# Merge and residual of a decoder step: the decode rows first, tile 0's merge groups inside their product, tile 7 last

## The chip, the cores and the metric

The kernel runs on one core of one Trainium2 chip. The metric is the device time of one execution in microseconds, less is better. A profile of one execution stands beside the times.

## The reference, cut to what matters

One decoder layer is applied to 1024 prompt tokens and to 8 decode tokens that share the weights (D_MODEL 1024, two kinds of attention, 32 experts of which each token takes two, a per-layer embedding). The stage of this document is `merge_out`, the norm behind it, and the router's logits.

```python
def project_in(x, g_mix, w_in):
    u = rmsnorm(x, g_mix)
    z = u @ w_in                       # q, k, v of both attentions and the gates ga, gb
    ...
def merge_out(x, oa, ob, ga, gb, w_oa, w_ob, w_out):
    ya = oa.reshape(*lead, H_G * HEAD_DIM) @ w_oa
    yb = ob.reshape(*lead, B_W) @ w_ob
    return x + (jax.nn.sigmoid(ga) * ya + jax.nn.sigmoid(gb) * yb) @ w_out
...
def hier_moe(u, w_rg, b_rg, w_re, b_re, w_up, w_gate, w_down):
    g_logit = (x @ w_rg) + b_rg        # 4 groups of experts, the best one is taken
    e_logit = (x @ w_re) + b_re        # 8 experts in it, the best two are taken
    ...
def channel_and_ple(x, p, g_moe, ..., g_ple, w_pg, w_pp):
    x = x + hier_moe(rmsnorm(x, g_moe), w_rg, b_rg, w_re, b_re, w_up, w_gate, w_down)
    gate = jax.nn.sigmoid(rmsnorm(x, g_ple) @ w_pg)
    return x + gate * (p @ w_pp)

def reference(...):                    # the same layer for both request groups
    oa = combine_groups([dilated_prompt(...) for g, (win, dil) in enumerate(DIL_PAIRS)])
    ob = sb_prompt(qb, kb, vb, b_sb[i])
    xp = merge_out(xp, oa, ob, ga, gb, w_oa[i], w_ob[i], w_out[i])
    xp = channel_and_ple(xp, p_prompt[i], *ffn_w)
    ...
    xs = merge_out(xs, oa, ob, ga, gb, w_oa[i], w_ob[i], w_out[i])
    xs = channel_and_ple(xs, p_sample[i], *ffn_w)
    y_prompt = rmsnorm(xp, g_final)
    y_sample = rmsnorm(xs, g_final)
```

All matrices are 32-bit floats. Rows of prompt and decode form 9 tiles: tiles 0 to 7 have 128 prompt rows, tile 8 (`QT`) the 8 decode rows; `TT` is 9, `NT` is 1032, `P` is 128, `KD` is 8 (1024 / 128).

## The kernel before, in words

The program is a chain of stages, each a block of its own, with all engines meeting between two blocks: norm and projection, decode attention, stick-breaking attention and gates, dilated attention, then `merge_and_residual` (908 to 1092 us of the profile), the routing, the experts and the finish. Only `merge_and_residual` is touched.

Every product is made of three (`products`, L96 to L98): a 32-bit operand is split into a high part (rounded to fp32r, by ScalarE's Copy) and a low part (the rest, by VectorE's subtraction), and TensorE adds high by low, low by high and high by high.

The stage does this. The transposed outputs `oaT` of the dilated attention are multiplied with w_oa (`m_wh`, `m_wl`) in *merge groups*. A group j covers some token columns (a slice of one to three tiles) and q of the 8 blocks of model columns, chosen so that q times the slice's width fits a bank of 512. SyncE loads three pieces for it, the gates ga and gb and the product yb (`load_gates`, one of three slots); ScalarE takes the sigmoid of both gates (`opened`); VectorE makes gb times yb, ga times TensorE's result and their sum (`gated`); ScalarE rounds the sum to its high part `mTh` (`high`), VectorE makes the low part `mTl` (`low`). TensorE's product of a group needs one of two banks, so group j waits for `gated(j - 2)`.

Before, the slices are tile 0 (2 groups), tiles 1 and 2 (4), tiles 3 to 5 (8) and tiles 6, 7 and 8 (8 of 264 columns). Tile 0's groups are computed at the opening, the others inside the *turns*: turn t multiplies the merged rows of tile t with w_out (8 steps k, in each step 6 matmuls of 512 columns), and behind the steps k that the table `PLACES` lists for t it computes one more group. w_out itself is split into `wh` and `wl` in 8 pieces during the opening and turn 0 (`load_out`, `high_out`, `low_out`; four raw pieces at a time), and turn 0 waits for each piece.

Behind turn t VectorE adds the residual x (`added`), ScalarE squares and sums (`square`) and stores the row as h_kept, VectorE and ScalarE make the inverse root (`norm_mean`, `norm_root`, `normed`), TensorE turns the normed row (`turn`, in two halves behind k = 5 and k = 7 of the next turn), VectorE copies it (`turned`), and TensorE multiplies it with the router's weights (`logits`, behind k = 1 of the turn after), and VectorE adds the bias (`biased`).

Each engine takes its own list strictly in the order of the program text, which is written out by hand in this stage. SyncE's list loads w_oa, the first gates and w_out, x of tile 0, the small router weights, then, once all eight pieces of w_out are split, g_moe (whose place overlays a raw piece), x of tiles 1 and 2, and then the gates of later groups, each as a slot comes free. In a turn ScalarE's list has the sigmoid of group j + 1 ahead of the high part of group j.

## Time and profile before

| | |
|---|---|
| median of 3 runs | 1906.78 us (1900.28 to 1906.87) |
| the profiled execution's own time | 1905.32 us |
| its span | 1903.7 us |
| TensorE busy (PE) | 1723.7 us, 91% |
| VectorE busy (DVE) | 1151.8 us, 61% |
| ScalarE busy (ACT) | 989.1 us, 52% |
| GpSimd busy (POOL) | 190.5 us, 10% |
| mean granted TensorE clock | 0.956 of full |

How it is read: times are microseconds from the start of the span. A row in order of time gives start, duration, engine, line of the kernel, operation, output <- inputs, shape, count, and in brackets how long the engine had been idle and what released it. PE is TensorE's matmuls, DVE VectorE, ACT ScalarE, SPq SyncE's DMA queue. The ends of matmuls are modelled, so the distance from one start to the next is the firmer figure. Tiles are named without their buffer number: `r_near` and `u` hold the gate slots and the x tiles, `m_ya` the banks of the merge groups, `r_acc` the result of a turn, `r_lg` the logits, `r_tp` the turned rows.

### The profile page before, as it was taken

What the parts mean: (1) busy time and instruction counts of PE and PEld (TensorE: products, weight loads), DVE (VectorE), ACT (ScalarE), POOL (GpSimd) and SP (SyncE); (2) the same over time, 40 slices, a digit from 0 to 9 for tenths busy, and PEclk for the clock granted to TensorE, in tenths of its full rate; (3) what the DMA queues carried; (4) which work ended last, traced back from release to release, by engine and by line L of the source; (5) the groups of instructions that cost most, each with busy time, mean ns of one, the idle gap of its engine ahead of it and who ended that gap; (6) DMA issues with size and microseconds to landing.
All of it is one profiled execution on the core that took longest, in us unless ns stands there. A gap on an engine that the chain in (4) does not pass through costs nothing. (4 is left out here: it accounts for less than half of the span.)

```text
span 1903.7 us, 27428 instructions
## 1 busy us (share of the span) xinstructions
PE 1723.7 (91%) x9880; PEld 1469.2 (77%) x9880; DVE 1151.8 (61%) x1466; ACT 989.1 (52%) x1439; POOL 190.5 (10%) x292
## 2 busy tenths in 40 slices
PE   6999999979899998988599877999999999996597
PEld 5999999978777776666488655888888888884485
DVE  5111222144388886332565366999999999995585
ACT  4221111111388884445443045877877778774354
POOL 1000111030000000300000021111111111101100
PEclk9999999989999999899699988999999999998799
DMA  6443455454352104321764158999999999993631
GB/s 188 128 134 112 130 170 162 130 172 157 111 190 78 57 34 131 114 76 59 257 205 143 66 202 306 376 380 377 372 386 376 378 380 378 381 380 136 248 135 68
DMA packets 163499, 393.31 MB, mean 207 GB/s; under 512 B 21475, under 2 KB 105043, under 8 KB 142932
## 3 DMA queue, kind: packets, MB, share of 16 engines
q1 hardware_dynamic: 125444, 312.35, 46.2%
q10 hardware_dynamic: 22544, 43.80, 6.3%
q0 software_dynamic: 15424, 36.00, 5.8%
q8 instruction: 55, 0.90, 0.2%
q14 instruction: 32, 0.26, 0.0%
HBM read 335.84 MB, written 80.58 MB: 219 GB/s over the span
## 5 line engine op out<-in xcount | busy, mean ns | idle before, releaser
L2627 DVE TENSOR_TENSOR x_wgl<-x_wg,x_wgh 128x2048 fp32r<-128x2048 f32 x66 | 148.3, 2289 | 37.7 <-ACT x_wgh L2564 20.0
L2627 DVE TENSOR_TENSOR x_wul<-x_wu,x_wuh 128x2048 fp32r<-128x2048 f32 x66 | 148.3, 2289 | 18.7 <-ACT x_wuh L2564 18.7
L96 PE MATMUL p_acc<-uh,p_wl 128*128 128x344 f32 x480 | 156.9, 327 | 0.8 <-DVE ul L431 0.8
L2649 DVE TENSOR_TENSOR x_wdl<-u,x_wdh 128x1024 fp32r<-128x1024 f32 x128 | 148.2, 1220 | 10.3 <-ACT x_wdh L2570 10.3
L97 PE MATMUL p_acc<-ul,p_wh 128*128 128x344 f32 x480 | 153.7, 320 | 0.0
L98 PE MATMUL p_acc<-uh,p_wh 128*128 128x344 f32 x480 | 153.6, 320 | 0.0
L462 DVE COPY u<-p_turn 128x512 f32<-128x512 f32 x40 | 25.8, 687 | 185.3 <-PE p_turn L283 185.3
L2570 ACT ACTIVATE x_wdh<-u 128x1024 fp32r<-128x1024 f32 x128 | 124.9, 1059 | 0.0
L389 ACT ACTIVATE p_zc<-p_acc 128x344 f32<-128x344 f32 x60 | 27.3, 458 | 178.7 <-PE p_acc L98 171.0
L2564 ACT ACTIVATE x_wgh<-x_wg 128x2048 fp32r<-128x2048 f32 x64 | 119.0, 1916 | 0.0
L2564 ACT ACTIVATE x_wuh<-x_wu 128x2048 fp32r<-128x2048 f32 x64 | 118.6, 1907 | 0.0
L96 PE MATMUL x_G<-x_wgh,x_xl 128*128 128x512 f32 x256 | 102.9, 402 | 6.1 <-DVE x_xl L2621 6.1
L96 PE MATMUL x_Y<-x_wdh,x_hl 128*128 128x512 f32 x256 | 103.7, 405 | 3.8 <-DVE x_hl L2644 3.8
L96 PE MATMUL x_U<-x_wuh,x_xl 128*128 128x512 f32 x256 | 103.4, 404 | 0.0
L98 PE MATMUL x_G<-x_wgh,x_xh 128*128 128x512 f32 x256 | 102.8, 402 | 0.0
L97 PE MATMUL x_G<-x_wgl,x_xh 128*128 128x512 f32 x256 | 102.2, 399 | 0.0
L98 PE MATMUL x_U<-x_wuh,x_xh 128*128 128x512 f32 x256 | 101.2, 395 | 0.0
L97 PE MATMUL x_U<-x_wul,x_xh 128*128 128x512 f32 x256 | 101.0, 394 | 0.0
L98 PE MATMUL x_Y<-x_wdh,x_hh 128*128 128x512 f32 x256 | 100.7, 393 | 0.0
L97 PE MATMUL x_Y<-x_wdl,x_hh 128*128 128x512 f32 x256 | 100.5, 393 | 0.0
L96 PEld LDWEIGHTS p_acc<-uh,p_wl 128*128 128x128 f32 x480 | 90.8, 189 | 2.2 <-issue 1.0
L98 PEld LDWEIGHTS p_acc<-uh,p_wh 128*128 128x128 f32 x480 | 90.6, 189 | 0.0
(401 smaller groups left out, 4561.7 us busy)
## 6 DMA issues: line engine op xcount, KB each, us to landing
x_wg<-in_w_gate SPq DMA_DIRECT2D x64, 1024.0 KB, 6.9
x_wu<-in_w_up SPq DMA_DIRECT2D x64, 1024.0 KB, 7.7
u<-in_w_down SPq DMA_DIRECT2D x32, 2048.0 KB, 12.1
zT<-p_zc ACTq DMA_DIRECT2D x30, 516.0 KB, 3.4
p_w<-in_w_in SPq DMA_DIRECT2D x30, 512.0 KB, 5.4
ztok<-u POOLq DMA_DIRECT2D x20, 512.0 KB, 4.6
f_y<-ys POOLq DMA_DIRECT2D x16, 512.0 KB, 5.6
u<-in_x_prompt SPq DMA_DIRECT2D x13, 512.0 KB, 4.6
```

Of the source, the lines that this page charges most:

```text
L96: pe.matmul(out, w_low, m_high, start=first, stop=False)
L97: pe.matmul(out, w_high, m_low, start=False, stop=False)
L98: return pe.matmul(out, w_high, m_high, start=False, stop=last)
L389: act.activation(zc[:, b, s * NS:(s + 1) * NS], acc[b * NSPLIT + s][:, 0:NS], ACT.Copy).then_inc(zc_full, 1)
L462: dve.tensor_copy(zk[:, b, t0:t0 + m, :], tp[n][:, :, :]).then_inc(zk_full, 1)
L2564: act.activation(wh[:, HALVES[half], :], w[:, HALVES[half], :], ACT.Copy).then_inc(full, 1)
L2570: act.activation(wdh[:, k, :], wd[:, b, k, :], ACT.Copy).then_inc(dh_full, 1)
L2627: dve.tensor_tensor(wl[:, s, :], w[:, s, :], wh[:, s, :], ALU.subtract).then_inc(full, 1)
L2649: dve.tensor_tensor(wdl[:, k, :], wd[:, b, k, :], wdh[:, k, :], ALU.subtract).then_inc(dl_full, 1)
```

## The change

The order of the tiles becomes 8, 0, 1, ..., 7: turn 0 is the 8 decode rows, turn t is tile t - 1. The slices become tile 8 (1 group of all 8 blocks, 8 columns), tile 0 (2 groups), tiles 1 and 2 (4), tiles 3 to 5 (8), tiles 6 and 7 (4 groups of 256 columns and two blocks). 22 groups become 19. Only the decode group is computed at the opening; tile 0's two stand behind k = 0 and k = 2 of turn 0. The decode rows' merged values have buffers of their own (`mdh`, `mdl`). The lists of SyncE, ScalarE and VectorE for the opening are interleaved anew, and the gates of group 3 are loaded ahead of the router's small weights, and no longer behind g_moe.

The diff, without the many places where only `rows(t)` became `rows(tile(t))`:

```diff
         KA, RAW, SLOTS_, XT, BANK, RING = 2, 4, 3, 3, 512, 6
-        SLICES = [(0, 1), (1, 3), (3, 6), (6, TT)]
-        GROUPS = []
+        tile = lambda n: QT if n == 0 else n - 1
+        SLICES = [(QT, TT), (0, 1), (1, 3), (3, 6), (6, QT)]
+        GROUPS, first_at = [], lambda a: 0 if a == QT else a + 1
         for a, b in SLICES:
             t0, n = a * P, min(b * P, NT) - a * P
             q = min(KD, BANK // n)
-            GROUPS += [(a, c, q, t0, n) for c in range(0, KD, q)]
-        PLACES = {0: (0, 1, 2, 3), 1: (0, 2, 4, 6), 2: (0, 1, 3, 5), 3: (0, 2, 4), 4: (0, 2, 4), 5: (0, 2)}
+            GROUPS += [(first_at(a), c, q, t0, n) for c in range(0, KD, q)]
+        PLACES = {0: (0, 2), 1: (0, 2, 4, 6), 2: (0, 2, 4, 6), 3: (0, 2, 4, 6), 4: (1, 4), 5: (1, 4)}
...
+        mdh, mdl = (sb(n, [P, KD, DEC], F32R) for n in ("r_mdh", "r_mdl"))
...
-        def merged(t, j):
+        def merged(t, of_decode, j):
...
-            return t[:, c:c + q, at:at + n]
+            return of_decode[:, c:c + q, :] if t0 == SEQ else t[:, c:c + q, at:at + n]
...
             load_gates(0)
             load_out(0)
+            load_gates(1)
             load_out(1)
-            load_gates(1)
+            load_gates(2)
             load_out(2)
             load_out(3)
             sp.wait_ge(ol_full, KA)
             load_x(0)
             for k in range(RAW, KD):
                 load_out(k)
-            load_gates(2)
+            load_gates(3)
...
                 for j in inside[t]:
-                    if j + 1 < len(GROUPS):
+                    if 3 < j + 1 < len(GROUPS):
                         load_gates(j + 1)
...
             for t in range(TT):
-                r, at = rows(t), t % RING * P
+                r, at = rows(tile(t)), tile(t) % RING * P
+                high, low = (mdh, mdl) if tile(t) == QT else (mTh[:, :, at:at + P], mTl[:, :, at:at + P])
...
-                        last = products(pe, acc[t % 2][0:r, cols], mTh[:, k, at:at + r], mTl[:, k, at:at + r],
+                        last = products(pe, acc[t % 2][0:r, cols], high[:, k, 0:r], low[:, k, 0:r],
                                         wh[:, k, cols], wl[:, k, cols], k == 0, k == KD - 1)
...
             opened(0)
             high_out(0)
+            opened(1)
             high_out(1)
-            opened(1)
+            high(0)
             high_out(2)
-            high(0)
+            opened(2)
             high_out(3)
             high(1)
-            for k in range(4, KD):
-                high_out(k)
-            opened(OPENING)
-            for t in range(TT + 1):
+            high_out(4)
+            high_out(5)
+            high(2)
+            high_out(6)
+            high_out(7)
+            opened(3)
+            for t in range(1, TT + 1):
...
             low_out(0)
+            gated(0)
             low_out(1)
-            gated(0)
+            low(0)
             low_out(2)
-            low(0)
             gated(1)
             low_out(3)
             low(1)
-            for k in range(4, KD):
-                low_out(k)
+            low_out(4)
+            gated(2)
+            low_out(5)
+            low(2)
+            low_out(6)
+            low_out(7)
             dve.wait_ge(cleared, 1)
-            for t in range(TT + 2):
+            for t in range(1, TT + 2):
...
```

VectorE's program from the first split of w_out on, before. `r_wl` is the low part of a piece of w_out, `r_mTl` that of a merge group, `m_ya` TensorE's result for a group:

```order
L1996 TENSOR_TENSOR r_wl<-u,r_wh 128x1024 x2
L1983 TENSOR_TENSOR r_near<-r_near 128x512
L1985 TENSOR_TENSOR r_near<-r_near,m_ya 128x512
L1988 TENSOR_TENSOR r_near<-r_near 128x512
L1996 TENSOR_TENSOR r_wl<-u,r_wh 128x1024
L1992 TENSOR_TENSOR r_mTl<-r_near,r_mTh 128x4x128
L1983 TENSOR_TENSOR r_near<-r_near 128x512
L1985 TENSOR_TENSOR r_near<-r_near,m_ya 128x512
L1988 TENSOR_TENSOR r_near<-r_near 128x512
L1996 TENSOR_TENSOR r_wl<-u,r_wh 128x1024
L1992 TENSOR_TENSOR r_mTl<-r_near,r_mTh 128x4x128
L1996 TENSOR_TENSOR r_wl<-u,r_wh 128x1024 x4
```

And the same engine after the change, behind the third split of w_out (three splits and the decode group's rows of 64 columns, with `r_mdl`, stand ahead of it):

```order
L1990 TENSOR_TENSOR r_near<-r_near 128x512
L1992 TENSOR_TENSOR r_near<-r_near,m_ya 128x512
L1995 TENSOR_TENSOR r_near<-r_near 128x512
L2003 TENSOR_TENSOR r_wl<-u,r_wh 128x1024
L1999 TENSOR_TENSOR r_mTl<-r_near,r_mTh 128x4x128
L2003 TENSOR_TENSOR r_wl<-u,r_wh 128x1024
L1990 TENSOR_TENSOR u<-u 128x512
L1992 TENSOR_TENSOR u<-u,m_ya 128x512
L1995 TENSOR_TENSOR u<-u 128x512
L2003 TENSOR_TENSOR r_wl<-u,r_wh 128x1024
L1999 TENSOR_TENSOR r_mTl<-u,r_mTh 128x4x128
L2003 TENSOR_TENSOR r_wl<-u,r_wh 128x1024 x2
```

Before, four splits in a row follow the second group; now the third group's three rows, which want TensorE's result, stand ahead of the last three splits.

SyncE's loads at the stage's beginning, the rows of before with - and those of after with +; the second number of `128x8x8` is the count of blocks, the last the columns of a run:

```order
-L1807 DMA r_near<-gT 128x4x128 x2
-L1807 DMA r_near<-ybT 128x4x128
-L1811 DMA u<-in_w_out 128x1024 x2
...
+L1809 DMA r_near<-gT 128x8x8 x2
+L1809 DMA r_near<-ybT 128x8x8
+L1813 DMA u<-in_w_out 128x1024
+L1809 DMA r_near<-gT 128x4x128 x2
+L1809 DMA r_near<-ybT 128x4x128
+L1813 DMA u<-in_w_out 128x1024
+L1809 DMA u<-gT 128x4x128 x2
```

The first gate loads have runs of 8 columns instead of 128, and three sets of gates are asked for ahead of the third piece of w_out, instead of two.

TensorE's end of the stage, before:

```order
L96 MATMUL r_acc<-r_wh,r_mTl 8x512
L97 MATMUL r_acc<-r_wl,r_mTh 8x512
L98 MATMUL r_acc<-r_wh,r_mTh 8x512
L1871 MATMUL r_tp<-ident,u 128x128 x4
L1881 MATMUL r_lg<-r_wr,u 128x36 x8
L1871 MATMUL r_tp<-ident,u 128x8 x8
L1881 MATMUL r_lg<-r_wr,u 8x36 x8
```

and after:

```order
L96 MATMUL r_acc<-r_wh,r_mTl 128x512
L97 MATMUL r_acc<-r_wl,r_mTh 128x512
L98 MATMUL r_acc<-r_wh,r_mTh 128x512
L1874 MATMUL r_tp<-ident,u 128x128 x4
L1884 MATMUL r_lg<-r_wr,u 128x36 x8
L1874 MATMUL r_tp<-ident,u 128x128 x8
L1884 MATMUL r_lg<-r_wr,u 128x36 x8
```

The last turning and the last logits have 128 rows now (`128x36`, `128x128`) instead of 8.

## Rows read from the trace of the kernel before

**Rows 1.** Two stretches: us, PE, PEld, DVE, ACT, POOL busy, granted clock, DMA.
```profile
917.00:927.50 10.50, 10.50 (x48) 10.31 (x48) 6.68 (x8) 6.08 (x7) 0.00 (x0) 0.50 0.95 360
...
1088.20:1091.30 3.10, 2.31 (x24) 1.94 (x24) 0.55 (x5) 0.00 (x0) 0.00 (x0) 0.50 0.08 11
```

**Rows 2.** TensorE in order of time, 917 to 962 us (start, us, engine, line, operation).
```profile
917.00 0.47 PE L96 MATMUL m_ya<-m_oh,m_wl 128*128 128x128 f32 x1 [17.82 <-DVE m_ol L2037]
...
927.08 0.41 PE L98 MATMUL m_ya<-m_oh,m_wh 128*128 128x128 f32 x1
...
930.74 0.80 PE L96 MATMUL r_acc<-r_wh,r_mTl 128*128 128x512 f32 x1 [3.25 <-DVE r_mTl L1992]
...
937.21 0.29 PE L96 MATMUL m_ya<-m_oh,m_wl 128*128 128x256 f32 x1
...
938.63 0.40 PE L96 MATMUL r_acc<-r_wh,r_mTl 128*128 128x512 f32 x1
...
940.02 0.28 PE L96 MATMUL m_ya<-m_oh,m_wl 128*128 128x256 f32 x1
...
949.70 0.58 PE L96 MATMUL m_ya<-m_oh,m_wl 128*128 128x256 f32 x1 [6.71 <-DVE r_near L1985]
...
960.50 0.34 PE L96 MATMUL m_ya<-m_oh,m_wl 128*128 128x384 f32 x1
...
961.55 0.39 PE L96 MATMUL r_acc<-r_wh,r_mTl 128*128 128x512 f32 x1
```

**Rows 3.** VectorE in order of time, 927 to 978 us.
```profile
927.53 0.69 DVE L1985 TENSOR_TENSOR r_near<-r_near,m_ya 128x512 f32<-128x512 f32 x1 [1.37 <-PE m_ya L98]
...
928.87 1.22 DVE L1996 TENSOR_TENSOR r_wl<-u,r_wh 128x1024 fp32r<-128x1024 f32 x1
...
930.00 0.69 DVE L1992 TENSOR_TENSOR r_mTl<-r_near,r_mTh 128x512 fp32r<-128x512 f32 x1
...
934.95 1.23 DVE L1996 TENSOR_TENSOR r_wl<-u,r_wh 128x1024 fp32r<-128x1024 f32 x1 [0.86 <-ACT r_wh L1929]
...
948.96 0.68 DVE L1985 TENSOR_TENSOR r_near<-r_near,m_ya 128x512 f32<-128x512 f32 x1
...
952.27 0.68 DVE L1985 TENSOR_TENSOR r_near<-r_near,m_ya 128x512 f32<-128x512 f32 x1
...
963.48 0.56 DVE L1992 TENSOR_TENSOR r_mTl<-r_near,r_mTh 128x384 fp32r<-128x384 f32 x1 [0.53 <-ACT r_mTh L1925]
...
966.40 0.55 DVE L1983 TENSOR_TENSOR r_near<-r_near 128x384 f32<-128x384 f32 x1
...
977.84 1.21 DVE L2002 TENSOR_TENSOR r_near<-r_near,r_acc 128x1024 f32<-128x1024 f32 x1
```

**Rows 4.** SyncE and ScalarE in order of time, 936 to 947 us.
```profile
936.60 0.43 SPq L1837 DMA_DIRECT2D u<-in_g_moe  x1
...
946.14 1.06 ACT L1918 ACTIVATE r_near<-r_near 128x1024 f32<-128x1024 f32 x1 [8.52 <-DMA r_near<-ybT]
```

**Rows 5.** VectorE and TensorE at the stage's end, in order of time.
```profile
1083.94 1.20 DVE L2002 TENSOR_TENSOR u<-u,r_acc 8x1024 f32<-8x1024 f32 x1
...
1088.28 0.59 PE L1871 MATMUL r_tp<-ident,u 8*128 8x8 f32 x4 [2.04 <-DVE u L2018]
...
1090.10 1.13 PE L1881 MATMUL r_lg<-r_wr,u 128*8 128x36 f32 x16 [0.28 <-DVE u L2026]
```

**Rows 6.** TensorE in order of time: logits inside turn 8, and the next stage.
```profile
1072.24 1.87 PE L1881 MATMUL r_lg<-r_wr,u 128*128 128x36 f32 x16
...
1100.19 1.12 PE L2247 MATMUL t_tpp<-ident,u 128*128 128x128 f32 x4 [8.96 <-DMA u<-in_p_sample]
```

**Rows 7.** The instructions on tile r_tp: min/median/max ns, first and last start.
```profile
L2026 DVE COPY u<-r_tp x18: 191/692/693, 975.8 to 1089.9; 128x512 f32<-128x512 f32 x16, 128x32 f32<-128x32 f32 x2
```

**Rows 8.** DMA issues: count, KB each, median us to landing.
```profile
h_kept<-u ACTq DMA_DIRECT2D x5, 512.0 KB, 2.6
...
r_wr<-in_w_rg SPq DMA_DIRECT2D x1, 16.0 KB, 5.0
```

More of the change, by code:

```diff
@@ L1816, in load_x @@
                     sp.wait_ge(h_out[t % XT], 16 * (t // XT))
-                sp.dma_start(xt[t % XT][0:rows(t), :], x_of(t)).then_inc(x_in[t % XT], 16)
+                sp.dma_start(xt[t % XT][0:rows(tile(t)), :], x_of(tile(t))).then_inc(x_in[t % XT], 16)
             for k in range(KA):
@@ L1864, in turn @@
             def turn(v, half):
-                r = rows(v)
+                r = rows(tile(v))
                 if half == 0:
@@ L1874, in logits @@
             def logits(v):
-                r = rows(v)
+                r = rows(tile(v))
                 if v == 0:
@@ L1921, in high @@
                 act.wait_ge(summed, j + 1)
-                first_tile = GROUPS[j][0]
-                if first_tile >= RING:
-                    act.wait_ge(acc_full, SLICES[-1][1] - RING)
-                act.activation(merged(mTh, j), split(part(j, 2), j), ACT.Copy).then_inc(mh_full, 1)
+                if GROUPS[j][3] == RING * P:
+                    act.wait_ge(acc_full, first_at(QT - RING))
+                act.activation(merged(mTh, mdh, j), split(part(j, 2), j), ACT.Copy).then_inc(mh_full, 1)
             def high_out(k):
@@ L1931, in square @@
             def square(t):
-                r = rows(t)
+                r = rows(tile(t))
                 act.wait_ge(h_full, t + 1)
                 act.activation(sq[0:r, :], xt[t % XT][0:r, :], ACT.Square, accum_out=st[0:r, 0, t:t + 1]).then_inc(ssq, 1)
-                act.dma_start(g["h_kept"][t * P:t * P + r, :], xt[t % XT][0:r, :]).then_inc(h_out[t % XT], 16)
+                act.dma_start(g["h_kept"][tile(t) * P:tile(t) * P + r, :], xt[t % XT][0:r, :]).then_inc(h_out[t % XT], 16)
             def norm_root(t):
-                r = rows(t)
+                r = rows(tile(t))
                 act.wait_ge(mean, t + 1)
@@ L1942, in row_out @@
             def row_out(t):
-                r = rows(t)
+                r = rows(tile(t))
                 act.wait_ge(u2_full, t + 1)
-                act.dma_start(g["xs"][t * P:t * P + r, :], u2[0:r, t % 2, :]).then_inc(moved[t % 2], 16)
+                act.dma_start(g["xs"][tile(t) * P:tile(t) * P + r, :], u2[0:r, t % 2, :]).then_inc(moved[t % 2], 16)
             for k in range(KA):
@@ L1991, in low @@
                 dve.wait_ge(mh_full, j + 1)
-                dve.tensor_tensor(merged(mTl, j), split(part(j, 2), j), merged(mTh, j), ALU.subtract).then_inc(ml_full, 1)
+                dve.tensor_tensor(merged(mTl, mdl, j), split(part(j, 2), j), merged(mTh, mdh, j), ALU.subtract).then_inc(ml_full, 1)
             def low_out(k):
@@ L1998, in added @@
             def added(t):
-                r = rows(t)
+                r = rows(tile(t))
                 dve.wait_ge(x_in[t % XT], 16 * (t // XT + 1))
@@ L2004, in norm_mean @@
             def norm_mean(t):
-                r = rows(t)
+                r = rows(tile(t))
                 dve.wait_ge(ssq, t + 1)
@@ L2009, in normed @@
             def normed(t):
-                r = rows(t)
+                r = rows(tile(t))
                 dve.wait_ge(root, t + 1)
@@ L2021, in turned @@
             def turned(v):
-                r = rows(v)
+                r = rows(tile(v))
                 need(dve, lg_full, v)
@@ L2028, in biased @@
             def biased(v):
-                r = rows(v)
+                r = rows(tile(v))
                 dve.wait_ge(lg_full, v + 1)
-                dve.tensor_tensor(logit[0:r, v, :], lg[0:r, 0:NR], br[0:r, :], ALU.add).then_inc(lg_read, 1)
+                dve.tensor_tensor(logit[0:r, tile(v), :], lg[0:r, 0:NR], br[0:r, :], ALU.add).then_inc(lg_read, 1)
             for k in range(KA):
```

## The prediction

> **What bounds the kernel now.** I read the page's busy shares first: TensorE is busy for 91% of the span, so what counts in this stage is where TensorE stands still or runs on half its clock. Then the stretches and TensorE's order of time from 908 to 1092 us, the only stage that the change touches. Four things are to be seen there.
>
> First, the two opening merge groups, 48 matmuls of 128 columns, start every 0.214 us (917.00 to 927.08, 47 steps) at a granted clock of 0.50, the lower of the two levels, 1.2 GHz [rows 1, 2]. Second, TensorE idles 3.25 us until the low half of tile 0's merge exists, and turn 0's product begins at 930.74 [rows 2]. Third, it idles 6.71 us before 949.70: a merge group wants a bank that VectorE has not read, VectorE had stood behind ScalarE, and ScalarE sat 8.52 us until the gates of group 3 landed and went on at 946.14 [rows 2, 4]. Those loads were issued only after the whole split of w_out (VectorE's last piece 934.95 + 1.23 = 936.2) and behind g_moe and two tiles of x; from the last split to ScalarE's start it is 10.0 us [rows 3, 4]. Fourth, the end: after the last product VectorE, ScalarE and TensorE go through add, square, root, scale, turn and logits one behind the other, from 1083.94 on, with the clock at 0.50 again [rows 1, 5]. The next stage waits for that, so any shift at this place is taken to move the whole rest one for one: I see no cover behind it.
>
> **The change part by part.** I follow the new order on the time axis of this trace; up to 917.0 nothing moves.
>
> *The opening.* Two groups of 24 matmuls go, one group of 48 matmuls of 8 columns comes. They save columns, but not weight loads: each still loads 128 columns of m_wh or m_wl. The nearest rows: at full clock 12 matmuls of 256 columns take 1.42 us (937.21 to 938.63), 0.118 each [rows 2], and 16 of 36 columns with a load of 128 take 1.87, 0.117 each [rows 6]. Few columns don't make the pair shorter, so at half clock I take the 0.214 of [rows 2]: 48 x 0.214 = 10.3, TensorE is through at 927.3 as now. Both ends: 0.107 (half of it) and 0.214.
>
> The Trainium skill says, in "TensorE: Matmul & The Clock Gate", section "LDWEIGHTS (loading the stationary operand)", that a load takes its columns divided by 1.2 in ns, 107 ns here; by that the group would take 5.1 us and not 10.3. The trace's own 0.214 at 128 columns does not agree with it, unless load and product added up there. It is rival D, whose price is worked out below from rows.
>
> VectorE then has products of 64 columns. 512 columns take 0.69 and 384 take 0.55 [rows 3], so 0.14 per 128 columns and about 0.2 for 64 (ends 0 and 0.55). Product at 927.5, sum to 928.05, then low_out(1), which stands between (1.13 from row to row, 928.87 to the next), then the low half: turn 0 starts at 929.5 instead of 930.74, **1.2 us earlier**.
>
> *Turn 0* is now the 8 decode rows. Its matmuls still stream 512 columns: six take 1.39 at full clock (938.63 to 940.02) [rows 2], so up to 2.8 at half, and I take 2.7. k=0 ends at 932.2; then tile 0's first group, 24 x 0.214 = 5.15, to 937.4 (the granted clock stayed at 0.50 through the ten microseconds of such matmuls [rows 1], so I don't count on a rise here); then k=1 and k=2, 2.8 at full clock and 5.4 at half, of which I take 4.7, since the first of them starts cold: to 942.1; the second group warm, 24 x 0.118 = 2.8, to 944.9. These 48 matmuls are new work, since the opening did not get shorter. Now the split of w_out hangs on it: VectorE has low_out(5), (6) and (7) behind gated(2), which waits for this second group. From its product (945.2) to low_out(5) 1.34 as now (927.53 to 928.87), then 1.13 for each of the three splits and 0.6 for low(2): the last piece of w_out is split at **950.6**, against 936.2. Turn 0 ends at 952.1.
>
> *Turn 1* (tile 0). The idle stretch before 949.70 comes back here in another form. SP still waits for all of wl before g_moe, x tiles 1 and 2 and then the gates of group 4, and ScalarE has opened(4) ahead of high(3). Group 3's own gates now come earlier, but its high half is queued behind that wait, and so are norm_root(0) and, on VectorE, low(3), normed(0), gated(4) and everything later. Landing: 10.0 us behind the last split now [rows 3, 4]; the four small router loads go ahead of that split, so I take 9 (8 to 10): ScalarE goes on at 959.6. Sigmoid 1.06, high and low 0.6 each: 961.9. The norm chain of turn 0 (before, it stood in no such place) costs 2.4: from 963.48 + 0.56 to 966.40 [rows 3]. Three more rounds of 3.3 (948.96 to 952.27 [rows 3]) or somewhat less, 3.2: 973.9. Two turned copies and TensorE's transposes between them, 0.9: added(1) starts at **974.8**. Now it is 977.84 [rows 3]. So far 3.0 us won. TensorE alone would be there at 970.3: 952.1 + 8 x 1.39 + 4 x 1.42 + 1.4 for turning. It waits some 4 us at its second turn.
>
> *The other turns.* From the second added to the last it is 106.1 us (977.84 to 1083.94, 7 turns, 4 groups of 384 and 8 of 264 columns) [rows 3, 5]. Now the same 7 turns hold 8 groups of 384 (1.05 each, 960.50 to 961.55 [rows 2]) and 4 of 12 matmuls of 256 (1.42): four more of 384, +4.2; +5.7 for the last; less 8 x 0.72 for the 264s (6 x 0.118 x 264/256), -5.8. Together **+4.1**. The last added starts at 1085.0, 1.1 us later.
>
> *The end* has 128 rows instead of 8. Add, square and scale cost the same, as columns set them (1.20 for 8 x 1024, 1.21 for 128 x 1024 [rows 3, 5]). Four transposes took 0.59 for 8 rows and 1.12 for 128 after a long idle [rows 5, 6]: +1.1 for two lots. The copies took 191 ns at least and 692 mostly [rows 7]: +1.0 for two. The 16 logit matmuls took 1.13 with loads of 8 columns [rows 5] and 1.87 with 128 at full clock [rows 6], so up to 3.7 at half; I take 3.3, +2.2. Together **+4.3** (3.0 to 4.7). The store of h_kept is 512 KB now and the block waits for it; it lands after 2.6 [rows 8], some 3 us before the logits: hidden.
>
> *The decode gates' loads.* Three loads of 1024 runs of 32 bytes each stand ahead of w_out on the queue. The only row alike is w_rg, 1024 runs of 16 bytes: 5.0 us to landing, in a queue behind others [rows 8]. A delay of the first pieces of w_out is free as long as VectorE waits for group 0, from the opening at 917.0 to 927.5. I take 0 and keep 3 x 5.0 us as the upper end (rival B).
>
> *Sum:* -3.0 + 4.1 + 4.3 = +5.4 us. The profiled execution took 1905.3 (span 1903.7 and 1.6 around it): **1910.7**. The median of the three runs shown is 1.5 above that execution, so against it the sum would be 1912.2; I stay with the first.
>
> **The rivals.**
> B, slower: the short runs. If the three loads take 5 us each, one behind another, everything behind them comes 15 us later. VectorE wants the second piece of w_out rounded at 928.05; from 917.0 that leaves 11.0 free at most, and high(0) is queued behind this piece on ScalarE, so turn 0 starts 15 - 11 = 4.0 later. That moves everything: 5.4 + 4.0 = +9.4, **1914.7**; each further microsecond per load adds 3. It decides from the point where that piece lands behind about 927. For it speaks the one row of short runs; against it that this row stood behind others' megabyte and more.
> The Trainium skill's "DMA: Bandwidth & Descriptors", Specifications, asks for 512 bytes a run for the full rate. The merge loads had just that (128 columns of 4 bytes), and no row here shows it alone; it makes B likelier than its row does.
>
> C, no stall in turn 1: the gates of group 4 land by 955, TensorE goes through and added(1) starts at 970.3. -7.5 + 4.1 + 4.3 = +0.9, **1906.2**. Against it: 2.3 MB stand between the last split and those gates, and the same loads took 10.0 us.
>
> D, short weight loads: 0.107 per pair, group 0 through at 922.2, turn 0 at 924.5 (VectorE then waits for the second piece of w_out). 5.0 less than the sum: +0.4, **1905.7**. With C as well it would be near 1901, the one way to a faster kernel.
>
> **How the numbers follow.** My own sum 0.50 (own range 1907 to 1914), B 0.20, C 0.15, D 0.10, anything else 0.05. The range goes from 1902 (C and D in part, and a run as low as the lowest shown) to 1917. 0.5%, 9.5 us, is about what a measurement of this kernel can tell from no change: the bounds are 1897.2 and 1916.3. Faster needs C, D and more: 0.04. Slower needs B in its upper half, or my sum with every term at its upper end: 0.12. Same: 0.84.
>
> **What would show it.** Right: group 0 of 48 matmuls spans 10 us; turn 0's first product at 929 to 930; a ScalarE wait of some 8 us for gates in turn 1, ending near 959 to 960; TensorE idle about 4 us before its second turn of turn 1; logits of the last tile over 3 us at half clock. Wrong: group 0 in 5 us (D); ScalarE waiting for w_out or for the first gates beyond 927 (B); no wait over 2 us in turn 1 (C). If the next stage's start moves by another amount than the total, the one-for-one step is wrong.

## The result and the profile after

| | before | changed |
|---|---|---|
| median of 15 executions, us | 1904.3 (1900.28 to 1906.87) | 1912.58 (1908.15 to 1918.47) |
| profiled execution / its span, us | 1905.32 / 1903.7 | 1911.49 / 1909.9 |
| mean granted TensorE clock | 0.956 | 0.956 |

The ratio is 1.0045, with an interval of 1.0036 to 1.0054: the changed kernel is slower by 8.3 us in the medians and by 6.2 in the two profiled executions. The interval is narrow and lies above 1, and the difference is still inside the 0.5% that the prediction called the same. Each experiment below ran beside the kernel before on its own chip; the medians of before in those comparisons were 1904.44, 1905.42 and 1904.9.

The page of the changed kernel, busy time by engine:

```profile
span 1909.9 us, 27489 instructions
PE 1732.1 (91%) x9928; PEld 1475.3 (77%) x9928; DVE 1150.0 (60%) x1454; ACT 987.9 (52%) x1433; POOL 190.9 (10%) x292
```

TensorE's share is what it was; its busy time holds matmuls at half clock, so a stretch at half clock is no idle time and hides in this share. The stage has to be read row by row. TensorE of the changed kernel in order of time (start us, us, engine, line, operation, out<-in, idle time before and what ended it):

```profile
916.24 0.38 PE L96 MATMUL m_ya<-m_oh,m_wl 128*128 128x8 f32 x1 [17.70 <-DVE m_ol L2044]
...
926.29 0.35 PE L98 MATMUL m_ya<-m_oh,m_wh 128*128 128x8 f32 x1
928.49 0.60 PE L96 MATMUL r_acc<-r_wh,r_mdl 128*8 128x512 f32 x1 [1.84 <-DVE r_mdl L1999]
...
931.02 0.31 PE L96 MATMUL m_ya<-m_oh,m_wl 128*128 128x128 f32 x1
...
969.39 0.59 PE L1874 MATMUL r_tp<-ident,u 8*128 8x8 f32 x4 [5.23 <-DVE u L2033]
...
991.09 0.66 PE L1874 MATMUL r_tp<-ident,u 128*128 128x128 f32 x4 [1.69 <-DVE u L2033]
...
1010.99 0.66 PE L1874 MATMUL r_tp<-ident,u 128*128 128x128 f32 x4 [1.70 <-DVE u L2033]
...
1090.81 1.11 PE L1874 MATMUL r_tp<-ident,u 128*128 128x128 f32 x4 [2.28 <-DVE u L2025]
...
1094.68 3.63 PE L1884 MATMUL r_lg<-r_wr,u 128*128 128x36 f32 x16 [0.78 <-DVE u L2033]
```

To be seen: the opening group starts 48 matmuls in 10.05 us with 8 columns each, 0.214 apart, as the 48 of 128 columns did [rows 2]. Turn 0 starts at 928.49. The idle 6.71 us in turn 0 [rows 2] is gone, and three idle stretches stand at the second turning of rows (the one behind k = 7): 5.23 us in turn 1, 1.69 and 1.70 in turns 2 and 3. The kernel before had one such stretch, of 1.59 us in its turn 1. At the end the last logits take 3.63 against 1.13 [rows 5].

Stretches of the changed kernel (us; PE, PEld, DVE, ACT, POOL busy; granted clock; DMA share; GB/s):

```profile
916.20:926.30 10.10, 10.06 (x48) 10.06 (x48) 1.36 (x2) 2.97 (x3) 0.00 (x0) 0.50 0.99 334
928.50:931.30 2.80, 2.80 (x8) 1.23 (x9) 1.76 (x2) 1.79 (x2) 0.00 (x0) 0.50 0.63 168
931.30:946.40 15.10, 14.92 (x90) 8.78 (x90) 10.24 (x12) 6.00 (x7) 0.00 (x0) 1.00 0.51 142
969.90:975.80 5.90, 5.90 (x16) 5.06 (x16) 2.75 (x5) 1.88 (x3) 0.00 (x0) 0.50 0.56 196
1090.80:1098.40 7.60, 5.86 (x24) 4.92 (x24) 1.50 (x4) 0.00 (x0) 0.00 (x0) 0.50 0.17 69
```

The clock came up at 931.3, 2.8 us into turn 0, and was at half again behind the 5.23 us of idleness: turn 2 runs to 975.8 on half of it. ScalarE and VectorE of the changed kernel in order of time:

```profile
915.80 0.31 ACT L1922 ACTIVATE r_near<-r_near 128x128 f32<-128x128 f32 x1
...
954.71 1.06 ACT L1922 ACTIVATE r_near<-r_near 128x1024 f32<-128x1024 f32 x1 [5.43 <-DMA r_near<-ybT]
```

```profile
942.53 2.35 DVE L2003 TENSOR_TENSOR r_wl<-u,r_wh 128x1024 fp32r<-128x1024 f32 x2
...
956.32 0.69 DVE L1999 TENSOR_TENSOR r_mTl<-r_near,r_mTh 128x512 fp32r<-128x512 f32 x1 [5.26 <-ACT r_mTh L1928]
...
970.13 1.21 DVE L2009 TENSOR_TENSOR r_near<-r_near,r_acc 128x1024 f32<-128x1024 f32 x1
...
1086.42 1.21 DVE L2009 TENSOR_TENSOR u<-u,r_acc 128x1024 f32<-128x1024 f32 x1
...
1098.86 0.19 DVE L2314 TENSOR_REDUCE t_gmax<-logit 128x9 f32<-128x36 f32 x1 [0.32 <-PEq L1727]
```

The last of these is the first work of the next stage. In the kernel before it stood here, in VectorE's order of time:

```profile
1091.77 0.19 DVE L2303 TENSOR_REDUCE t_gmax<-logit 128x9 f32<-128x36 f32 x1 [0.32 <-PEq L1727]
```

I cut both stages at the same four marks: the first opening matmul, the second `added`, the last `added`, and the next stage's first reduction. Both openings are counted from their own first matmul, since what lies before differs by 0.76 us without a reason in the change.

| piece | before | changed | difference | predicted |
|---|---|---|---|---|
| opening to second `added` | 977.84 - 917.00 = 60.84 | 970.13 - 916.24 = 53.89 | -6.95 | -3.0 |
| the other seven turns | 1083.94 - 977.84 = 106.10 | 1086.42 - 970.13 = 116.29 | +10.19 | +4.1 |
| the end | 1091.77 - 1083.94 = 7.83 | 1098.86 - 1086.42 = 12.44 | +4.61 | +4.3 |
| stage | 174.77 | 182.62 | +7.85 | +5.4 |

From the reduction to the end of the span it is 1903.7 - 1091.77 = 811.93 before and 1909.9 - 1098.86 = 811.04 after. So 7.85 in the stage, less 0.76 ahead of it and 0.89 behind it, give the 6.2 us of the spans.

### The profile page after: what moved, and what is told of

The parts are those of the page before. It is cut to its first block and busy times, and to the rows that moved or that the text cites. A ratio compares the mean times of both kernels' runs of the same rounds, so it can differ in the third digit from the quotient of the medians.

```text
span 1909.9 us, 27489 instructions
## 1 busy us (share of the span) xinstructions
PE 1732.1 (91%) x9928; PEld 1475.3 (77%) x9928; DVE 1150.0 (60%) x1454; ACT 987.9 (52%) x1433; POOL 190.9 (10%) x292
## 5 line engine op out<-in xcount | busy, mean ns | idle before, releaser
L2660 DVE TENSOR_TENSOR x_wdl<-u,x_wdh 128x1024 fp32r<-128x1024 f32 x128 | 148.2, 1220 | 10.3 <-ACT x_wdh L2581 10.3
```

The lines of the kernel that those rows point to most:

```text
L2660: dve.tensor_tensor(wdl[:, k, :], wd[:, b, k, :], wdh[:, k, :], ALU.subtract).then_inc(dl_full, 1)
```

## The experiments

The four marks are the measure throughout, since the rest of the program moves by itself: the opening started between 912.66 and 920.94 us in the thirteen profiles, whatever was changed behind it, and single executions of the changed kernel lie ten microseconds apart. "Stage" is the time from the first opening matmul to the next stage's reduction. In experiments with added matmuls their results go to a bank from which nothing reads them.

| kernel | opening to first / second `added` | turns 2, 3, 4 | end | stage | time, ratio to before |
|---|---|---|---|---|---|
| before | 41.85 / 60.84 | 18.04, 15.93, 15.95 | 7.83 | 174.77 | |
| changed | 30.65 / 53.89 | 22.27, 19.89, 16.54 | 12.44 | 182.62 | 1912.58, 1.0045 |
| e1_gates4_early | 34.88 / 54.23 | 21.15, 19.88, 16.54 | 11.98 | 181.37 | 1910.67, 1.0031 (1.0020 to 1.0043) |
| e1_again | 31.09 / 50.81 | 21.03, 19.88, 16.54 | 12.44 | 178.29 | 1907.54, 1.0014 (0.9998 to 1.0030) |
| e2_places_0135 | 30.84 / 53.93 | 19.43, 18.83, 16.55 | 12.44 | 178.77 | 1911.08, 1.0038 (1.0025 to 1.0050) |
| e3_warm_turn1 | 31.11 / 54.42 | 19.56, 19.90, 16.53 | 12.43 | 180.44 | 1913.74, 1.0055 (1.0036 to 1.0074) |
| e4_warm_tail | 30.52 / 54.10 | 22.06, 19.89, 16.55 | 9.87 | 180.06 | 1911.58, 1.0034 (1.0020 to 1.0048) |
| e5_warm_opening | 31.50 / 53.82 | 21.10, 19.85, 16.54 | 12.43 | 181.34 | 1913.72, 1.0040 (1.0025 to 1.0054) |
| b1_before_gates_early | 40.40 / 60.77 | 18.04, 15.91, 15.96 | 7.83 | 174.69 | 1906.09, 1.0004 (0.9991 to 1.0017) |
| b2_decode_group_alone | 42.17 / 61.16 | 18.71, 17.98, 25.34 | 7.82 | 185.69 | 1916.72, 1.0056 (1.0039 to 1.0073) |
| c1_before_gates_345 | 38.65 / 59.36 | 18.04, 15.93, 15.96 | 7.83 | 173.30 | 1903.65, 0.9988 (0.9974 to 1.0002) |
| c2_after_all_three | 31.26 / 50.80 | 19.75, 19.68, 16.54 | 9.87 | 174.23 | 1906.51, 1.0008 (0.9992 to 1.0023) |
| c3_before_all | 36.82 / 58.40 | 18.07, 15.91, 15.95 | 7.10 | 171.62 | 1904.82, 1.0001 (0.9988 to 1.0013) |

Turn 5 took 16.55 in the changed order and 15.19 in that of before, the last three turns 13.68 or so in both. (Only b2 has its long turn at 4 and then 13.68.)

### The wait for the gates of group 4

On the changed kernel, SyncE's list:

```diff
             load_gates(3)
+            load_gates(4)
             sp.dma_start(wr[:, :, 0:NG], kp("w_rg")).then_inc(small_in, 16)
...
-                    if 3 < j + 1 < len(GROUPS):
+                    if 4 < j + 1 < len(GROUPS):
```

> The changed kernel with one set of loads moved: the gates of group 4 are asked for right behind those of group 3, ahead of the router's small weights, of g_moe and of x tiles 1 and 2. My theory: the 5.2 us that TensorE stands still at the end of turn 1, and the half clock behind it (69 to 76 us into the 900s, about 3 us lost), come from ScalarE waiting for these gates. Then ScalarE's wait of 5.4 us goes, low(3) comes 4 us earlier, the idle time at turn 1's second turning falls to about 1 us, the clock stays full, and the stage is 7 us shorter (5 to 8). Rival: the stall is VectorE's own four rounds of 3.3 us and the norm chain; then less than 1.5 us is won and the stall stays at 4 us or more.

TensorE of this kernel in order of time, and two stretches of its turn 0:

```profile
970.82 0.41 PE L1875 MATMUL r_tp<-ident,u 8*128 8x8 f32 x4 [1.60 <-DVE u L2034]
```

```profile
929.40:941.40 12.00, 12.00 (x41) 7.39 (x42) 5.95 (x8) 4.32 (x5) 0.00 (x0) 0.50 0.31 94
941.40:951.70 10.30, 10.12 (x57) 5.40 (x55) 6.06 (x8) 3.48 (x4) 0.00 (x0) 1.00 0.80 227
```

The stall shrinks from 5.23 to 1.60 us and the way from first to second `added` from 23.24 to 19.35: the long wait of ScalarE came from the gates' position in SyncE's list. But the stage gains only 1.25, because in this execution the clock came up 12.0 us into turn 0 instead of 2.8, and turn 0 took 34.88 - 30.65 = 4.2 more. Was that the new order of the loads, or chance? The same kernel again:

> The changed kernel with the gates of group 4 early once more, unchanged, for a second look at the clock in turn 0. My theory: the moment at which the clock rises in turn 0 differs from execution to execution (2.7 us into it in one look, 12 us in another of the same instructions up to there), and costs up to 5 us. With an early rise the stage is 4 to 5 us shorter than in the first look, 176 to 178 us from the first opening matmul to the next stage. Rival: the order of the loads itself delays the rise; then this look shows it at 12 us again.

Now the rise was early (first `added` at 31.09) and the stage took 178.29, 4.3 less than the changed kernel's. So the same kernel does both, and the order of the loads does not force the late rise. Of the seven profiles with this opening and this turn 0 one had it; it is worth 4.2 us when it comes. In the other six the clock came up between 2.7 and 4.3 us into turn 0.

The 7 us (5 to 8) that were expected of this edit did not come, not even with the early rise. The step that failed is "the clock stays full": 1.60 and 1.90 us of idleness were left at the second turning, and the clock fell there or 1.3 us behind it, so that turn 2 still took 21.15 and 21.03.

### Where turns 2 and 3 stall

```diff
-        PLACES = {..., 2: (0, 2, 4, 6), 3: (0, 2, 4, 6), ...}
+        PLACES = {..., 2: (0, 1, 3, 5), 3: (0, 1, 3, 5), ...}
```

> The changed kernel with the merge groups of turns 2 and 3 behind k = 0, 1, 3, 5 instead of 0, 2, 4, 6 (the places that the kernel before had in its turn 2). My theory: the two stalls of 1.7 us at the second turning of turns 2 and 3 come from VectorE's last group standing ahead of the turned copies; they go, 3.4 us less. Rival: the groups then wait for their bank or gates instead and nothing is won (within 1 us).

TensorE of this kernel in order of time:

```profile
993.00 0.65 PE L1874 MATMUL r_tp<-ident,u 128*128 128x128 f32 x4 [0.27 <-DVE u L2033]
...
1011.83 0.66 PE L1874 MATMUL r_tp<-ident,u 128*128 128x128 f32 x4 [0.69 <-DVE u L2033]
```

The two turns take 19.43 + 18.83 instead of 22.27 + 19.89, 3.9 less. Of this the shorter stalls are 1.69 + 1.70 - 0.27 - 0.69 = 2.4. The rest is not the places: in this execution turn 2 left the half clock after 3.4 us (974.1 to 977.5) and not after 6.4 (969.4 to 975.8), worth half of the difference, 1.5. By the order of VectorE's list, with a group behind k = 6 its gating stands just ahead of the copies that TensorE waits for; behind k = 5 it has more time.

The kernel before shows the same pair in its own trace. Its turn 1 had its groups behind k = 0, 2, 4, 6 and idled at the second turning; its turn 2, behind k = 0, 1, 3, 5, did not. TensorE of the kernel before, turn 1 and turn 2:

```profile
976.53 0.66 PE L1871 MATMUL r_tp<-ident,u 128*128 128x128 f32 x4 [1.59 <-DVE u L2026]
...
994.58 0.66 PE L1871 MATMUL r_tp<-ident,u 128*128 128x128 f32 x4
```

### The half clock behind the stall

```diff
+            def fill(into, n):
+                for _ in range(n):
+                    pe.matmul(into[:, 0:512], wh[:, 0, 0:P], wh[:, 0, 0:512], start=True, stop=True)
...
+                    if k == 7 and t == 1:
+                        fill(acc[0], 20)
```

> The changed kernel with 20 matmuls of 512 columns (wh by wh, result thrown away) on TensorE in the idle time of turn 1, ahead of its second turning; the result is the same. They take 4.6 us of the 5.2 idle. My theory: turn 2 lost 3 us to the half clock that the idle time brought (24 matmuls at 0.427 instead of 0.232 us and so on); the clock stays full and the stage is 3.0 us shorter (2 to 3.5), with the stall itself unchanged. Rival: VectorE's rounds set turn 2's length, not the clock; then nothing moves, within 1 us.

TensorE of this kernel in order of time, and the stretches of the fill and of turn 2's begin:

```profile
963.09 4.72 PE L1869 MATMUL r_acc<-r_wh 128*128 128x512 f32 x20
968.76 0.41 PE L1878 MATMUL r_tp<-ident,u 8*128 8x8 f32 x4 [0.95 <-DVE u L2039]
```

```profile
962.50:968.80 6.30, 5.35 (x25) 4.08 (x23) 4.49 (x8) 2.00 (x3) 0.00 (x0) 1.00 0.86 273
968.80:975.80 7.00, 7.00 (x48) 5.86 (x49) 4.19 (x9) 4.61 (x7) 0.00 (x0) 1.00 0.57 187
```

Twenty matmuls in the idle place keep the clock at 1.00. Turn 1 stays as long as it was (23.31), turn 2 falls from 22.27 to 19.56: the 5.23 us of idleness cost 2.7 more in the turn behind them. The size of this price varies: turn 2 took 22.06 us in e4 and 21.10 in e5, whose edits do not touch it, behind stalls of 5.38 and 4.59, so it was 1.5 to 2.7. The stalls of 1.69 and 1.70 us at the end of turns 2 and 3 had no such price, as turn 3 (19.90 here, 19.89 in the changed kernel) shows. The stage is 2.2 shorter; the median is not (1.0055), and its interval overlaps that of the changed kernel. A gain of 2 us is not to be told in medians of this kernel.

### The end

```diff
+            fill(acc[1], 3)
             logits(TT - 2)
-            for half in range(2):
-                turn(TT - 1, half)
+            fill(acc[1], 9)
+            turn(TT - 1, 0)
+            fill(acc[1], 3)
+            turn(TT - 1, 1)
+            fill(acc[1], 3)
             logits(TT - 1)
```

> The changed kernel with 18 matmuls of 512 columns (result thrown away) in TensorE's idle places behind the last product: 3 ahead of the logits of tile 6, 9 behind them, 3 behind each of the two last turnings. My theory: of the end's 4.6 us more than before, about 2.8 come from the half clock: transposes of 4 fall from 1.11 to 0.60 us and the last logits from 3.63 to 1.9, less 0.3 for fillers in the way: 2.5 us less (2 to 3). Rival: the rise needs more work than the fillers give and the clock stays at half; then 0 to 1 us is lost.

TensorE of this kernel in order of time:

```profile
1091.24 0.66 PE L1878 MATMUL r_tp<-ident,u 128*128 128x128 f32 x4
...
1094.19 1.98 PE L1888 MATMUL r_lg<-r_wr,u 128*128 128x36 f32 x16
```

The transposes fall from 1.11 to 0.66, the logits from 3.63 to 1.98, the end from 12.44 to 9.87. So 2.6 of the 12.44 us are the half clock. The end of 8 rows takes 7.83 at half clock (before) and 7.10 with such matmuls in its idle places (c3 below), so 128 rows cost 4.6 more at half clock and 2.8 more at full clock.

### The opening

```diff
+            for _ in range(28):
+                pe.matmul(acc[1][:, 0:P], ident[:, :], ident[:, :], start=True, stop=True)
             for j in range(OPENING):
                 group(j)
```

> The changed kernel with 28 matmuls of ident by ident (128 columns, 32 bits, result thrown away) ahead of the opening group, while TensorE waits for the low half of w_oa and of oaT. In the profile of the changed kernel the clock is at half through all of the opening group (48 matmuls, 10.0 us) and until 2.7 us into turn 0; in that of the run with early gates it stayed there until 12 us into turn 0, and turn 0 was 4.2 us longer. My theory: the opening is bound by weight loads at half clock. If the fillers lift the clock and it stays up, the opening group takes 5.2 us, turn 0 starts some 3 to 5 us earlier (then w_out's second split is the limit) and its first product runs at full clock, 5 us or more off the stage and a narrower spread of the times. Rival 1: the clock falls back within the opening group, since it streams only 8 columns a matmul: 0 to 2 us. Rival 2: the fillers take longer than the idle time and delay the stage: 0 to 4 us lost.

Stretches of this kernel: the start of group 0, the rest of it, and turn 0's begin:

```profile
917.80:920.20 2.40, 2.39 (x21) 2.40 (x22) 1.36 (x2) 0.78 (x2) 0.00 (x0) 0.99 1.02 326
920.20:926.00 5.80, 5.80 (x28) 5.80 (x28) 0.00 (x0) 2.03 (x2) 0.00 (x0) 0.50 1.09 368
928.00:935.00 7.00, 7.00 (x28) 5.42 (x29) 1.72 (x2) 1.76 (x2) 0.00 (x0) 0.50 0.45 152
```

The clock was up when group 0 began, 0.11 us a matmul, and fell after 2.4 us although no gap stood in the group. One of 0.81 us stood just ahead of it, between the added matmuls and the group, so this run alone does not show that it was the group that brought the clock down. Turn 0 started 2.1 us earlier (10.14 behind the first matmul instead of 12.25) and stayed at half clock through the 7 us shown and until 937.1, 9 us in all, so it ended 0.85 later than in the changed kernel (31.50 against 30.65). Warming ahead of this group buys nothing that lasts.

### One part of the change alone, on the kernel before

First the earlier gate loads, then the decode rows as a slice of their own:

```diff
             load_gates(2)
+            load_gates(3)
+            load_gates(4)
...
-                    if j + 1 < len(GROUPS):
+                    if 4 < j + 1 < len(GROUPS):
```

> The kernel before with the gates of groups 3 and 4 asked for right behind those of group 2, ahead of the router's small weights, g_moe and x. My theory: the 6.7 us idle time at 949.7 and the half clock behind it come from this order of loads alone, and not from the order of the tiles; then ScalarE's wait of 8.5 us goes, turn 1 starts at about 952 instead of 959 and the stage is 5 to 7 us shorter, without any of the change. Rival: the wait moves to the gates of group 5 or to VectorE's rounds, and less than 2 us is won.

ScalarE and TensorE of this kernel in order of time:

```profile
949.64 1.06 ACT L1920 ACTIVATE u<-u 128x1024 f32<-128x1024 f32 x1 [8.35 <-DMA u<-ybT]
```

```profile
955.31 0.79 PE L96 MATMUL r_acc<-r_wh,r_mTl 128*128 128x512 f32 x1 [7.12 <-DVE r_mTl L1994]
```

The wait of 8.52 us for one group's gates [rows 4] became one of 8.35 for a later group's, and the 6.71 idle us of turn 0 [rows 2] became 7.12 ahead of turn 1. The stage took 174.69, as before.

```diff
-        SLICES = [(0, 1), (1, 3), (3, 6), (6, TT)]
+        SLICES = [(0, 1), (1, 3), (3, 6), (6, QT), (QT, TT)]
...
-        PLACES = {..., 3: (0, 2, 4), 4: (0, 2, 4), 5: (0, 2)}
+        PLACES = {..., 3: (0, 2, 4), 4: (0, 3)}
```

> The kernel before with one part of the change alone: the decode columns get a merge group of their own (8 blocks, 8 columns, 48 matmuls) and tiles 6 and 7 have 4 groups of 256 columns, placed in turns 3 and 4; the order of the turns stays as before, tile 8 last. My theory: the 48 more matmuls are bound by their loads of 128 columns, 0.107 to 0.118 us each at full clock in a stretch where TensorE doesn't wait: 5.1 to 5.7 us more, less 0.3 for 264 columns that became 256; the stage is 4.5 to 5.5 us longer and its end still takes 7.3 us. Rival: small matmuls hide, and it is 0 to 1 us.

Stretches of this kernel in turn 4; the decode group of 48 matmuls runs from 1023.14 to 1031.27:

```profile
1020.30:1023.10 2.80, 2.80 (x14) 2.32 (x14) 1.58 (x3) 0.67 (x2) 0.00 (x0) 1.00 0.00 0
1023.10:1025.40 2.30, 2.30 (x22) 2.26 (x20) 0.00 (x0) 0.00 (x0) 0.00 (x0) 0.98 0.70 212
1025.40:1031.30 5.90, 5.90 (x30) 5.90 (x29) 0.00 (x0) 0.00 (x0) 0.00 (x0) 0.50 0.03 9
1031.30:1035.60 4.30, 4.30 (x11) 3.41 (x12) 0.78 (x4) 0.26 (x1) 0.00 (x0) 0.51 0.30 122
```

The stage took 185.69, 10.9 more than before, and neither theory had that. TensorE had no idle time from 1010 us to the end of the group. The clock was at 1.00, and the 48 matmuls of 8 columns went 2.3 us at 0.111 each, then at 0.213 with the clock at 0.50, and the 4.3 us behind them stayed there. Turn 4 took 25.34 against 15.95. A slice of 8 columns cost about 10 us in this busy place: 8.1 for its matmuls and some 2 for the half clock behind them. In the changed kernel it replaced two groups in an opening that was at half clock already, and cost nothing there.

### Can either order be mended?

On the kernel before, the gates of group 5 early as well:

```diff
+            load_gates(3)
+            load_gates(4)
...
+            load_gates(5)
             sp.wait_ge(wl_full, KD)
...
-                    if j + 1 < len(GROUPS):
+                    if 5 < j + 1 < len(GROUPS):
```

> The kernel before with the gates of groups 3, 4 and 5 ahead of g_moe and of x tiles 1 and 2 (the run with groups 3 and 4 alone had its stall move to the gates of group 5, which stood behind those loads: 7.1 us before turn 1). My theory: now no wait for gates over 2 us is left, added(0) comes 33 to 35 us behind the first opening matmul instead of 41.9, and the stage is 5 to 7 us shorter than the kernel before's 174.8. Rival: VectorE's rounds take the place, or g_moe and x come late and VectorE waits for them in turn 1; then less than 3 us.

TensorE of this kernel in order of time:

```profile
957.56 0.80 PE L96 MATMUL r_acc<-r_wh,r_mTl 128*128 128x512 f32 x1 [5.81 <-DVE r_mTl L1995]
```

The idle time is still 5.81 us ahead of turn 1: 1.5 us came of it, less than the 5 to 7 expected. The trace shows what holds it now. SyncE and ScalarE of this kernel in order of time:

```profile
944.57 0.47 SPq L1840 DMA_DIRECT2D u<-in_g_moe  x1
...
945.55 0.65 SPq L1817 DMA_DIRECT2D u<-in_x_prompt  x1
946.44 0.84 SPq L1807 DMA_DIRECT2D r_near<-gT  x2
947.32 0.44 SPq L1807 DMA_DIRECT2D r_near<-ybT  x1
```

```profile
955.42 0.84 ACT L1921 ACTIVATE r_near<-r_near 128x768 f32<-128x768 f32 x1 [5.01 <-DMA r_near<-ybT]
```

The wait has moved once more, to the gates of group 6. They stand behind g_moe and two tiles of x, 512 KB each, and the last of them was there 955.42 - 947.32 = 8.1 us after its issue; the next load of the same size, issued at 952.05, landed in 4.8. They could not simply be asked for earlier either: VectorE was done with their slot at 945.72 + 0.69 = 946.41. What a fourth slot would bring was not tested.

On the changed kernel the first, second and fourth edit together (gates of group 4 early, places 0, 1, 3, 5, the fill at the end):

> The changed kernel with the three edits that each gave something: gates of group 4 early, groups of turns 2 and 3 behind k = 0, 1, 3, 5, and the fillers at the stage's end. My theory: the gains add up, 182.6 less 3.9 (gates, with an early rise of the clock in turn 0), 3.9 and 2.6 makes 172 us from the first opening matmul to the next stage, 2 to 3 less than the kernel before; with a late rise 176. Rival: the gates and the places hide one another (both act on turn 2), 175 or more.

174.23, 8.4 less than the changed kernel and 0.5 less than before. The medians give 1.0008 (0.9992 to 1.0023), an interval that lies wholly below that of the changed kernel (1.0036 to 1.0054): the three causes together are worth what the change had cost, in the times too. It is still 2 us more than the 172 expected. The places paid less here: turn 3 took 19.68 with 1.53 us idle. Why was not tested.

On the kernel before, c1, the 28 matmuls of e5 and a fill at the end (7, 1 and 1 matmuls, 3 ahead of them):

> The run with gates 3, 4 and 5 early, on the kernel before, with fillers ahead of the opening (28 of ident by ident) and in the idle places of the end (3, 7, 1, 1 of 512 columns). The opening groups stream 128 columns here, where the fillers' clock fell back after 2.4 us in the group of 8 columns. My theory: 128 columns keep the clock, the 48 opening matmuls take 5.3 us instead of 10.1, turn 0 starts 3 to 4 us earlier at full clock, the end takes 0.5 to 1 us less: 4 to 6 us off the stage beyond the early gates. Rival: the clock falls back as before, 1 to 2 us off.

Stretches of this kernel's opening:

```profile
912.70:914.30 1.60, 1.60 (x15) 1.60 (x15) 0.17 (x1) 1.60 (x3) 0.00 (x0) 0.99 1.16 352
914.30:921.50 7.20, 7.20 (x36) 7.20 (x34) 6.42 (x8) 4.44 (x5) 0.00 (x0) 0.50 1.02 388
```

Matmuls of 128 columns lost the clock too, after 1.6 us, with a gap of 1.18 us just ahead of them. The rival had it: 1.7 us beyond c1 instead of 4 to 6. The stage is the shortest of all, 171.62, 3.2 less than before, but the median is 1.0001 of it. No version was shown to beat the kernel before in its time.

## Why the prediction came out as it did

The median, 1912.58, is 1.9 us above the forecast of 1910.7 and inside its range. The medians moved by 8.3 and the stage by 7.85 where 5.4 was said, and two terms were mis-sized in opposite directions, by 3.9 and 6.1 us. That the sum came out near is in part luck. The base helped as well: the profiled execution to which the 5.4 was added lay 1.0 above the median of before, so of the 2.9 us by which the shift was missed only 1.9 show.

**The opening, -1.2: right.** "48 x 0.214 = 10.3, TensorE is through at 927.3": the matmuls start 0.214 apart and span 10.05. Turn 0 starts 12.25 behind the first of them, forecast 12.5; before it was 13.74, so the term was 1.5 where 1.2 was said. The Trainium skill ("TensorE: Matmul & The Clock Gate", section "LDWEIGHTS (loading the stationary operand)") has a load take its columns divided by 1.2 in ns, 107 ns for 128. The runs agree only at full clock (0.111 in b2); at half clock the pair took 0.214, and rival D, which had 0.107 there, falls.

**Turn 0: failed.** The step said that the clock stays at half through the first merge group inside turn 0 and most of k = 1, hence the last split of w_out at 950.6 and turn 0's end at 952.1. The clock rose 2.8 us into turn 0; the last split ended at 942.53 + 2.35 = 944.9 and turn 0's sum was taken at 946.9. Counted from the first opening matmul the last split came 28.6 us behind it instead of 33.6, 5.0 early; the wait behind it was 0.8 longer than forecast and the rest 0.2, which leaves the 3.9 us of the first line of the table. From the opening's ten microseconds at 0.50 [rows 1] I inferred that such matmuls could not bring the clock up; after six matmuls of 512 columns they ran at 1.00. One execution (e1) did it my way, with the rise 12 us into turn 0, and the other six had it 2.7 to 4.3 us into it, so both belong in such a term, with the value nearer the early one.

**Turn 1: right in mechanism, near in size.** ScalarE waited 5.43 us for the gates of group 4, where some 8 were said, and went on at 954.71, 9.8 us behind the last split, forecast 9 in 8 to 10. From there to `added` 15.4, forecast 15.2. TensorE idled 5.23 at its second turning, forecast "some 4". e1 showed that it was the position of those loads: with them earlier 1.6 to 1.9 remain. Rival C, no stall, falls.

**The other turns, +4.1: mis-sized, they cost 10.2.** The count of matmuls was right: 13.68 for a bare turn and 4 x 1.05 for four groups of 384 give 17.9. Turn 2 took 22.27 = 17.9 + 2.7 + 1.7, turn 3 19.89 = 17.9 + 1.7 + 0.3. The missing terms are the half clock behind the turn 1 stall (2.7, e3) and the two stalls of 1.69 and 1.70 where a group stands behind k = 6 (e2): 6.1 together. I took turns 2 and 3 at the rate of before, where places 0, 1, 3, 5 had let VectorE's copies through in turn 2, and I forecast a stall without charging the turn behind it. The kernel before showed both prices: 1.59 us idle in its turn 1 with the places 0, 2, 4, 6 (the row stands with e2), and behind its own stall of 6.71 the clock was 0.56 until 953.0.

```profile
949.70:953.00 3.30, 3.30 (x15) 3.22 (x16) 2.57 (x5) 0.77 (x2) 0.00 (x0) 0.56 0.79 239
```

(A stretch of the kernel before.)

**The end, +4.3: right, 4.6.** Transposes 1.11 for four, logits 3.63 where I took 3.3 and named 3.7 as the upper end. The larger store of h_kept was issued at 1087.68, and a store of this size landed after 2.6 us [rows 8], ahead of the last logits at 1094.68: hidden.

**The decode gates' loads, 0: right.** The sigmoid for group 0 ran at 915.80 without a wait on a load, ahead of the first matmul. The loads of 32-byte runs landed like this (DMA issues of the changed kernel: count, KB each, median us to landing):

```profile
r_near<-gT SPq DMA_DIRECT2D x2, 32.0 KB, 4.8
r_near<-ybT SPq DMA_DIRECT2D x1, 32.0 KB, 5.3
```

Rival B had the time of one load right (5.0) and its consequence wrong: they pass side by side and were issued from 907.6 on. Their price was another: the issue of the third one (908.69) took SyncE 3.43 us, so the first piece of w_out was asked for at 912.16, where the kernel before had asked at 910.13. ScalarE waited 0.29 us for the second piece (920.19), and VectorE wanted that piece only at 927.08: it cost nothing. The Trainium skill ("DMA: Bandwidth & Descriptors", Specifications) asks for 512 bytes a run for the full rate; these runs had 32, and no run here shows what rate they reach.

**One for one: right.** What follows the stage took 811.93 before and 811.04 after, and lay between 811.0 and 812.6 in all the experiments.

What stays open: what sets the moment of the clock's rise in turn 0 (2.7 to 4.3 or 12.0 us with the same instructions), why stalls of 1.6 to 1.9 us brought the clock down in turn 1 (e1, c2) and stalls of 1.7 us in turns 2 and 3 did not, and why stages shorter by 2 to 3 us (e3, e4, c3) did not show in the medians, whose spread from execution to execution is larger than that.

## What to carry to other kernels

Price a long stall twice: its own length, and the half clock of the work behind it; here 4.6 to 5.4 idle us cost 1.5 to 2.7 more. A small slice that saves columns saves no weight loads, and in a busy place it can cost the clock: 48 matmuls of 8 columns made a turn 9 us longer, so put such a slice where the clock is low anyway, or leave it part of a wider one, as in the kernel before. Where a group stands in a turn can be priced from a turn of the old kernel that has the same places. A stall that comes from a position in a load queue moves to the next load when one load is moved; look for what is behind it before counting a gain.

## What was unexpected of the hardware

- The granted clock fell while TensorE had no gap: 2.3 us into a run of matmuls of 8 columns that load 128 each, behind ordinary work at 1.00 (b2). It fell 2.4 us (e5) into such a run and 1.6 us into one of 128 columns (c3) as well, but there idle gaps of 0.81 and 1.18 us stood just ahead of the run. The 24 matmuls of 128 columns inside turn 0 of the changed kernel (931.02 to 933.85) kept it at 1.00.
- Behind a stall of 5.1 to 5.2 us the clock was at half for 6.4 us in one execution and 3.4 in another (e2). It also fell at or shortly behind the stalls of 1.6 to 1.9 us at the end of turn 1 (turn 2 took 21.15 and 21.03 in the two runs of e1, against 19.56 where the clock stayed up), and it stayed at 1.00 behind the stalls of 1.7 us at the end of turns 2 and 3.
- The same instructions in turn 0 met the rise after 2.7 to 4.3 us in six executions and after 12.0 in one, which cost 4.2 us.
